# Projecting all heads' values in one stage ahead of the head loop

## The edit

The values of all heads (three groups of attention values, 4 x 128 columns each, and 4 x 256 columns of the linear attention's) are projected in five blocks of 512 weight columns, in one stage in the first head at tick 24: activations stationary, 512 weight columns moving, tokens on partitions. ScalarE evicts each 128x512 tile, and it is stored in DRAM; each head loads its values from there in the order in which its units take them. The transposes of the attention's values and VectorE's copies after them go. A head keeps its 432 ticks, but has 13 slabs: steps run at one a tick up to tick 72, and at two in three ticks after it. Gate slabs move to other places and rows, and the loop over the heads is written out instead of being a loop of the program. The ticks of the attention and of the linear attention are the same numbers as before.

```diff
-    SLOTS = 18
+    SLOTS = 13
+    TICKS, LEAD = 432, 72
+    COLS = 512
+    VBLOCKS = (3 * H * P + H * DV) // COLS
+    def steps_to(tick):
+        return tick if tick <= LEAD else LEAD + (tick - LEAD) * (24 * SLOTS - LEAD) // (TICKS - LEAD)
...
-        Z_OF = [0, 1, 2, 3, 4, 5, 0, 1, 2, 3, 4, 5, 0, 1, 2, 3, 4, 5]
+        Z_OF = [0, 1, 3, 4, 0, 1, 3, 4, 5, 2, 1, 2, 3]
...
+            def load_gv(h, e):
+                src = val_d[3 + h // 2][640 * e:640 * e + 640, (h % 2) * DV:(h % 2) * DV + DV]
+                pool.dma_start(VALUE_ROWS[e], src.rearrange("(n p) v -> p n v", p=P)).then_inc(gv_loaded, 16)
+            for i in range(VBLOCKS * NT):
+                blk, tile = divmod(i, NT)
+                pool.wait_ge(val_evac, VAL_EVAC + i + 1)
+                pool.sem_inc(pool_passed, 1)
+                pool.dma_start(val_d[blk][tile * P:tile * P + P, :], val_out[:, i % 5, :]).then_inc(val_stored[i % 5], 16)
...
+            def values_tile(i):
+                blk, tile = divmod(i, NT)
+                out, tok = bank[3 + i % 5][:], slice(tile * P, tile * P + P)
+                if i >= 5:
+                    pe.wait_ge(val_evac, VAL_EVAC + i - 4)
+                for k in range(KT):
...
+                    wh, wl = val_hi[blk % 2][:, k, :], val_lo[blk % 2][:, k, :]
+                    nc.tensor.matmul(out, act_hi[:, k, tok], wh, start=k == 0, stop=False, skip_group_check=True)
+                    nc.tensor.matmul(out, act_hi[:, k, tok], wl, start=False, stop=False, skip_group_check=True)
+                    mm = nc.tensor.matmul(out, act_lo[:, k, tok], wh, start=False, stop=k == KT - 1, skip_group_check=True)
+                mm.then_inc(val_done, 1)
...
-                for i in {9: (0,), 10: (1,), 14: (2,)}.get(tau, ()):
...
-                    for m in range(4 * i, min(4 * i + 4, BLK)):
-                        mm = nc.tensor.transpose(bank[6 if i == 1 else 5][:, (m % 4) * P:(m % 4 + 1) * P],
-                                                 vz[:, m * P:m * P + P], ident[:])
-                    mm.then_inc(vt_done, 1)
...
             for h in range(H):
-                for tick in range(24 * SLOTS):
-                    t, c, k = tick // 24, tick % 24 // 8, tick % 8
...
+                for tick in range(TICKS):
+                    if h == 0 and tick == 24:
+                        for i in range(VBLOCKS * NT):
+                            values_tile(i)
+                    for s in range(steps_to(tick), steps_to(tick + 1)):
+                        t, c, k = s // 24, s % 24 // 8, s % 8
...
-                        mm = steps((N_HEAD + t) % 2, c, k, k + 1, KT, act_hi, act_lo)
+                        mm = steps(w_slot(N_HEAD + t + h * SLOTS), c, k, k + 1, KT, act_hi, act_lo)
```

More of the change, by code:

```diff
@@ L93, in slab_chunks, with tick_of @@
         return 3 * n
+    def steps_to(tick):
+        return tick if tick <= LEAD else LEAD + (tick - LEAD) * (24 * SLOTS - LEAD) // (TICKS - LEAD)
+    def tick_of(step):
+        return next(v for v in range(TICKS) if steps_to(v + 1) > step)
+    assert steps_to(TICKS) == 24 * SLOTS
+    EVACUATED = {tick_of(8 * q + 7) + 1: divmod(q, 3) for q in range(3 * SLOTS)}
+    SPLIT = {tick_of(24 * t) + 1: t for t in range(SLOTS)}
     with ExitStack() as ctx:
@@ L128, in encoder @@
         x_in = at("x_in", [P, NT, 1024], F32, O_WORK)
+        val_hi = [at(f"val_hi{b}", [P, KT, COLS], FR, O_WORK + r * ROW) for b, r in enumerate((10, 1))]
+        val_lo = [at(f"val_lo{b}", [P, KT, COLS], FR, O_WORK + r * ROW + 16384) for b, r in enumerate((10, 1))]
+        val_raw = [at(f"val_raw{b}", [P, KT, COLS], F32, O_WORK + r * ROW + 16384) for b, r in enumerate((10, 1))]
+        val_out = at("val_out", [P, 5, COLS], F32, O_WORK + 8 * ROW)
         x_sq = at("x_sq", [P, 1024], F32, O_WORK + 8 * ROW)
@@ L184, in encoder @@
         bias_b = at("bias_b", [P, P], F32, shared + 5120)
+        const_tmp = at("const_tmp", [P, 640], F32, shared + 2048)
         amat = at("amat", [P, 2, P], F32, shared)
@@ L236, in encoder @@
         unused_d = dram("unused_scratch", [D])
+        val_d = [dram(f"values{b}_scratch", [T, COLS]) for b in range(VBLOCKS)]
         x1_d = dram("x1_scratch", [D, T])
@@ L282, in encoder @@
         sq_made, sq_folded = sem("sq_made"), sem("sq_folded")
-        vt_done, vn_ready = sem("vt_done"), sem("vn_ready")
+        v_loaded = [sem(f"v_loaded{g}", 0) for g in range(3)]
+        gv_loaded = sem("gv_loaded", 0)
         scores_done, max_done, exp_done = sem("scores_done"), sem("max_done"), sem("exp_done")
@@ L315, in encoder @@
         first_loaded = sem("first_loaded", 0)
+        val_high, val_low, val_done, val_evac = x_high, x_low, x_tr, x_sumsq
+        VAL_HIGH, VAL_LOW, VAL_DONE, VAL_EVAC = 3 * KT, 3 * KT, 3 * KT, 7
         h_ready, xs_sum, xs_high, xs_low = sem("h_ready"), sem("xs_sum"), sem("xs_high"), sem("xs_low")
@@ L332, in encoder @@
         x1_back = [g_loaded, xn_loaded[0], xn_loaded[1], ob_stored]
-        X1_BACK = (32 * KT, 16 * KT, 16 * KT, 16 * H)
+        VAL_STORED = 16 * VBLOCKS * NT // 5
+        X1_BACK = (VAL_STORED + 32 * KT, VAL_STORED + 16 * KT, VAL_STORED + 16 * KT, 16 * H)
         p_loaded, p_tr, p_high, p_low = sem("p_loaded", 0), sem("p_tr"), sem("p_high"), sem("p_low")
+        val_loaded = [raw_loaded, [first_loaded, first_loaded]]
+        RAW_LOADED, FIRST_LOADED, X1_STORED = 16 * ((VBLOCKS + 1) // 2), 32 * (VBLOCKS // 2), (VAL_STORED, 0)
+        val_stored = [p_loaded, xn_loaded[0], xn_loaded[1], g_loaded, x1_stored[0]]
         pg_sig, pp_done, y_ready, yt_done, yt_read, y_stored = (
@@ L467, in encoder @@
         T_CW, T_COMBINE = 269, 283
[L468 to L471, removed]
+        V_LOADS = (6, 6, 4)
         T_GLA, GSTEP = 352, 6
@@ L737, in _, with load_values @@
             sp.wait_ge(primed, 2)
-            with sp.Fori(0, H) as h:
+            def load_values(b):
+                c = C_AV + COLS * b if b < 3 else C_GV + COLS * (b - 3)
+                if b == 1:
+                    sp.wait_ge(x_tr, 3 * KT)
+                    sp.sem_inc(sp_passed, 1)
+                elif b > 1:
+                    sp.wait_ge(val_done, VAL_DONE + NT * (b - 1))
+                    sp.sem_inc(sp_passed, 1)
+                for e in range(2):
+                    k = slice(HALF_K * e, HALF_K * e + HALF_K)
+                    sp.dma_start(val_raw[b % 2][:, k, :], w_in[:, k, c:c + COLS]).then_inc(val_loaded[b % 2][e], 16)
+            for h in range(H):
                 n = N_HEAD + h * SLOTS
@@ L741, in _ @@
                 for g in range(3):
-                    cols += [C_AK + g * H * P + h * P, C_AQ + g * H * P + h * P, C_AV + g * H * P + h * P]
-                cols += [C_GK + h * DK, C_GQ + h * DK, C_GV + h * DV, C_GV + P + h * DV, C_GG + h * DV, C_GG + P + h * DV]
-                cols += [C_GATE + j * P + h * (3 * P) for j in range(3)]
+                    cols += [C_AK + g * H * P + h * P, C_AQ + g * H * P + h * P]
+                gates = [C_GATE + j * P + h * (3 * P) for j in range(3)]
+                cols += [C_GK + h * DK, C_GQ + h * DK, gates[0], gates[1], C_GG + h * DV, C_GG + P + h * DV, gates[2]]
                 for t, c in enumerate(cols):
[L746 to L750, removed]
+                    load(n + t, w_in[:, :, c:c + P])
+                    if h == 0 and t == 0:
+                        load_values(0)
+                    if h == 0 and t == 2:
+                        for b in range(1, VBLOCKS):
+                            load_values(b)
             for j in range(REST):
@@ L875, in _ @@
                 pool.sem_inc(pool_passed, 1)
-            iot = ar[:, 11, 0:256]
-            neg = ar[:, 11, 256:512]
+            iot = const_tmp[:, 0:256]
+            neg = const_tmp[:, 256:512]
             def distance(first):
@@ L921, in _ @@
                 pool.sem_inc(pool_passed, 1)
-            m = ar[:, 11, 512:640]
+            m = const_tmp[:, 512:640]
             nc.gpsimd.memset(m, 1.0).then_inc(pool_own, 1)
@@ L937, in store_gate, with gate_rows @@
                 pool.dma_start(gate_d[rows, :], zrow).then_inc(stored, 16)
+            def gate_rows(h, j):
+                return slice((3 * h + j) * P, (3 * h + j + 1) * P)
             def store_stats(h, g):
@@ L955, in store_stats, with load_v @@
                         pool.dma_start(dst, src).then_inc(stat_stored, 16)
-            start = own.base + own.n
-            with pool.Fori(0, H) as h:
-                own.enter(h, 2)
+            def load_v(h, g):
+                into = z[:, 3 * (g % 2) + 2, :].rearrange("p (m d) -> p m d", d=P)
+                src = val_d[g][:, h * P:h * P + P]
+                s, p = src[0:TS, :], src[TS:T, :]
+                if g == 0:
+                    sv, pv = (t.rearrange("(m e l) d -> e l m d", e=2, l=64) for t in (s, p))
+                    todo = [(into[64:P, 0:8, :], sv[0]), (into[0:64, 1:8, :], sv[1][:, 0:7, :]), (into[0:64, 0:1, :], sv[1][:, 7:8, :]),
```

(216 more changed lines are left out.)

45 lines of the change are left out of this document (15 added, 30 removed).

## The computation

```python
h = rms_norm(x, norm_mix_g)
z = h @ w_in                       # one projection, columns split:
gq, gk, gv, gg, gaf, gab, aq, ak, av, gate_a, gate_b = jnp.split(z, ...)
# branch A: chunked linear attention of 4 heads (keys 128, values gv 256 wide), two directions
# branch B: dilated attention, 3 groups x 4 heads, all 128 wide, values av
o_g, lse_g = dilated_group(qa[:, :, gi], ka[:, :, gi], va[:, :, gi], ...)
merged = sigmoid(gate_a) * (o_a @ w_branch_a) + sigmoid(gate_b) * (o_att @ w_branch_b)
x = x + merged @ w_out             # then the MLP and the last gated branch
```

## The kernel as it stood

| | before |
|---|---|
| time, median of 3 | 2551.32 us (2551.09 to 2553.78) |
| span of the profiled execution | 2554.1 us |
| PE busy (matmuls) | 2527.9 us, 99% |
| DVE busy | 1570.7 us, 61% |
| ACT busy | 1091.4 us, 43% |
| share of the chain that ended last | PE 95%, DVE 2%, DMA 1% |
| granted TensorE clock, 0 to 1400 us | 1.00 in each stretch of 50 us |
| PE busy in 50 us stretches of the head loop | 50.00, but for 48.27 from 350 to 400 |

### One profiled run, no edit

One profiled execution on the slowest core, in us unless ns is written; L12 is line 12 of the kernel. 1 busy time (PEld: TensorE's weight loads), 2 busy tenths in 40 slices (PEclk: granted clock), 3 DMA queues, 4 the chain that ended last, 5 costly groups with the idle time before them and its releaser, 6 DMA issues.

```text
span 2554.1 us, 40693 instructions
## 1 busy us (share of the span) xinstructions
PE 2527.9 (99%) x15579; PEld 2330.5 (91%) x15579; DVE 1570.7 (61%) x2308; ACT 1091.4 (43%) x1762; POOL 238.9 (9%) x397
## 2 busy tenths in 40 slices
PE   7999999999999999999999999999999999999999
PEld 6889888898888988889888888899999999999998
DVE  5545454563554644546433353988888777677988
ACT  5554245441544424544343343633333333333664
POOL 4001000100001000010010011011111210000000
PEclk9999999999999999999999999999999999999999
DMA  3122121221212212122162233144444762543203
GB/s 118 34 26 74 46 75 26 35 75 36 76 34 35 75 46 65 34 32 78 48 253 102 99 113 115 53 162 143 136 133 146 277 230 90 169 141 108 88 1 91
DMA packets 197514, 237.49 MB, mean 93 GB/s; under 512 B 13928, under 2 KB 168112, under 8 KB 197328
## 3 DMA queue, kind: packets, MB, share of 16 engines
q0 software_dynamic: 33808, 136.16, 16.9%
q1 hardware_dynamic: 161664, 98.33, 13.6%
q10 hardware_dynamic: 1856, 0.53, 0.1%
HBM read 169.78 MB, written 65.02 MB: 92 GB/s over the span
## 4 chain that ended last, share of the span: by engine, by line
PE 95%; DVE 2%; DMA 1%; issue 1%; ACT 0%; SPq 0%; POOL 0%; DVEq 0%; ACTq 0%
PE banks L1189 16%; PE banks L1191 16%; PE banks L1190 16%; PE banks L1602 6%; PE banks L1604 6%; PE banks L1603 6%; PE banks L1525 4%; PE banks L1526 4%; PE banks L1527 4%; PE banks L1293 2%; PE banks L1431 2%; PE banks L1430 2%; PE banks L1432 2%; PE banks L1272 1%; PE banks L1404 1%; PE banks L1388 1%
## 5 line engine op out<-in xcount | busy, mean ns | idle before, releaser
L1189 PE MATMUL banks<-act_hi,w_hi 128*128 128x512 f32 (+1 forms) x2016 | 735.5, 365 | 2.5 <-DVE w_lo L2263 2.5
L1191 PE MATMUL banks<-act_hi,w_lo 128*128 128x512 f32 (+1 forms) x2016 | 716.0, 355 | 0.0
L1190 PE MATMUL banks<-act_lo,w_hi 128*128 128x512 f32 (+1 forms) x2016 | 715.1, 355 | 0.0
L1191 PEld LDWEIGHTS banks<-act_hi,w_lo 128*128 128x128 f32 x2016 | 380.8, 189 | 54.8
L1189 PEld LDWEIGHTS banks<-act_hi,w_hi 128*128 128x128 f32 x2016 | 381.6, 189 | 51.3 <-DVE w_lo L2263 3.1
L1190 PEld LDWEIGHTS banks<-act_lo,w_hi 128*128 128x128 f32 x2016 | 382.1, 190 | 48.0
L1602 PE MATMUL banks<-op,ring 128*128 128x320 f32 x1088 | 338.2, 311 | 3.9 <-issue 3.9
L1604 PE MATMUL banks<-op,ring 128*128 128x320 f32 x1088 | 337.1, 310 | 0.0
L1603 PE MATMUL banks<-op,ring 128*128 128x320 f32 x1088 | 337.1, 310 | 0.0
L1893 ACT ACTIVATE work<-banks 128x512 f32<-128x512 f32 (+4 forms) x204 | 101.1, 502 | 277.6 <-PE banks L1191 277.1
L1602 PEld LDWEIGHTS banks<-op,ring 128*128 128x128 f32 x1088 | 204.8, 188 | 4.6 <-issue 4.6
(11 more groups left out here) (382 smaller groups left out, 4818.7 us busy)
## 6 DMA issues: line engine op xcount, KB each, us to landing
w_raw<-in_w_in_dram SPq DMA_DIRECT2D x76, 512.0 KB
operand_scratch<-work POOLq DMA_DIRECT2D x112, 320.0 KB, 2.7
op_f<-operand_scratch POOLq DMA_DIRECT2D x28, 1280.0 KB, 6.7
w_raw<-in_w_mlp_dram SPq DMA_DIRECT2D x48, 512.0 KB, 5.7
work<-gate_scratch POOLq DMA_DIRECT2D x16, 640.0 KB, 5.4
gate_scratch<-work POOLq DMA_DIRECT2D x15, 640.0 KB, 3.3
raw<-in_w_mlp_dram SPq DMA_DIRECT2D x16, 512.0 KB, 5.8
work<-weight_scratch POOLq DMA_DIRECT2D x12, 640.0 KB, 6.0
```

Source lines behind the costliest of these rows:

```text
L1189: nc.tensor.matmul(out, wh, rh, start=first and k == 0, stop=False, skip_group_check=True)
L1190: nc.tensor.matmul(out, wh, rl, start=False, stop=False, skip_group_check=True)
L1191: mm = nc.tensor.matmul(out, wl, rh, start=False, stop=k == kt - 1, skip_group_check=True)
```

## On the chip

The edit cost 5.8% of the run time.

The changed kernel takes 2699.32 us (median of 4 runs, 2698.2 to 2701.32) against 2551.23 us: a ratio of 1.058, with a 95% interval of 1.0565 to 1.0595. It is 148 us slower; 2620 us, at most 2665, was forecast.

The account below looks back on a forecast made before the run. TensorE was taken to bound the kernel where the change acts: 2551 us, less 21 saved, plus 100 of new waiting over four heads, gives 2630; a little off for neighbours makes 2620 us, range 2575 to 2665.

Parts of the forecast that it names:

- The saving of 21 us on TensorE: Values as 1200 matmuls of 512 columns instead of slabs and 256-column matmuls: about 8 us; 120 transposes gone: 13 us more.
- The waits: In the head loop, thinned filler from tick 72 leaves TensorE waiting 10 and 15 us per head; four heads: 100 us.
- two chains of VectorE and ScalarE: Sums of squares to normalized keys and queries, and decay projections to decays; both keep their length while ticks thin.
- Before the units' first scores: Wait for normalized keys and queries: 3.8 us in two units of a head, 2.1 in the first, 10 per head.
- the chain ahead of the linear attention: Decay projections (tick 268) to result needed at tick 348: 80 thinned ticks hold 32.5 us; 15 us of waiting per head.
- such neighbours: Neighbours said to get less in the way; a little taken off the 2630 us sum, giving 2620 us.
- The sum: Whole kernel: 2551 - 21 + 100 = 2630 us, before a little was taken off.
- The strongest way to the other side: Chains wait for ticks and have hidden slack, so only the saving is left: 2530 us; faster by over 0.2% given 0.08.

## Review

### Why the forecast of slower was right, and its size wrong

The main cause: the change takes matmul work out of a head loop whose other work needs it as cover. With 13 slabs (128 weight columns against all tokens each) in the 432 ticks of a head instead of 18, TensorE reaches fixed points of the program before VectorE and ScalarE do, stands still for 107 us in all, and after most of its longer waits runs at half clock for some microseconds (granted clock 0.50), which costs another 49 us. With spare matmuls in the place of the removed ones the waits and the half clock were gone and the time was 2807.2 us, of which 276 us were the spare matmuls: without waits the change would have been worth 21 us.

The forecast's points, one by one:

- **The saving of 21 us on TensorE: right.** The value stage ran 272 us (273 forecast), and the run with every tick filled by spare matmuls gives 2807.2 - 276 = 2531 us against 2552.2, 21 us less.
- **The waits: right in mechanism, and near in their total partly by luck.** The forecast set the length of two chains of VectorE and ScalarE against the thinned filler beside them. 100 us were forecast and 107 measured. Before the units' first scores: 39 forecast, 43.1 measured (twelve waits of 3.5 to 3.7 us; the first unit of a head, for which 2.1 was forecast, waits as long as the others). In the chain ahead of the linear attention: 60 forecast, 48.6 measured: 34.8 at its end, and 13.8 (the other 0.7 of the 14.5 was there at the start-up before, too) in its middle, for a weight split that stands behind VectorE's combination. Most of the 11 us less is the half clock again: it slowed the filler between these two waits by some 9 us. Not forecast were 9.0 us before the output norm and 7.9 us of short waits in the attention blocks; these 17 us make up for the 11. The forecast had taken 10 us off its sum for such neighbours, which no row supported.
- **The sum: wrong, and this is the step that failed.** "2551 - 21 + 100" prices every matmul at the full clock, which was granted in every stretch before (1.00). TensorE hardly stood still there: in the head loop its longest wait was 1.7 us. In the changed kernel, after a wait of 3.66 us, the granted clock was 0.50 and 512-column matmuls started 0.43 us apart instead of 0.23, until some 6 us after the wait's end. Summed over the head loop in stretches of half a microsecond, (1 - granted clock) x busy time of TensorE is 49.3 us. That term was missing; with the measured waits but without it the sum would be 2551 - 21 + 107 = 2637 us, inside the forecast's 2575 to 2665. With matmuls put into the waits, so that TensorE did not stand still, the clock stayed at 0.999 and the kernel took 2664.1 us, 35 less than without them, though it did more.
- **What is left.** -21 + 107 + 49 makes 135 of 148 us; 13 us are in no idle row. Some 10 of them are seen in the distance from one matmul's start to the next, with idle rows and half clock taken out: small matmuls of the attention and the linear attention that both kernels have take that much longer in the changed one (the scores of 192 columns 0.187 us each against 0.151, the attention's values 0.118 against 0.110), and with every tick filled they are back at 0.155 and 0.108. They are probably waits that do not show as idle, since a 512-column matmul counts as busy 0.39 us but the next one can start after 0.23; that was not tested.
- **The strongest way to the other side, that the chains have slack: wrong.** They had next to none. With the same filler dense at the chains and thinner elsewhere (2646.8 us) the waits before the scores and the linear attention all but went, but 42 us of waits stood in the attention blocks instead of 8. In neither distribution that was tried did 13 slabs cover what 18 had covered.

On the share of the page: VectorE's 61% of the span looked like room for a loop that is a quarter shorter. But it is an average; ahead of the linear attention VectorE works without a pause for over 30 us, and a shorter cover there turns into waiting one for one.

### What to carry to other kernels

Matmuls that fill the time of other engines' chains are not free to take out: before moving them to a stage of their own, measure each chain from its releasing matmul to the one that needs it, and compare that with the filler that stays between the two. Price a wait of TensorE twice, its length and the half-clock stretch that can follow it (here 49 us behind 107 us of waits), unless that stretch itself falls ahead of another wait. If a wait cannot be removed, idle matmuls in it can be worth their time (35 us here).

### What the runs showed of the hardware that was not expected

The clock fell after waits as short as 2.24 us, but not after each of them. Stretches of 4 us of the changed kernel around the output norm of the first head, whose matmul comes at 585.11 us after such a wait, and of the third head, where it comes at 1137.74 us after one of the same length: stretch, its length, busy us of PE, PEld, DVE, ACT and POOL (and counts), granted clock of TensorE, DMA share, GB/s.

```profile
580.00:584.00 4.00, 2.87 (x16) 2.32 (x14) 3.90 (x4) 3.97 (x5) 0.00 (x0) 1.00 0.00 0
584.00:588.00 4.00, 2.89 (x16) 2.79 (x17) 3.93 (x3) 3.08 (x5) 0.00 (x0) 0.81 0.00 0
588.00:592.00 4.00, 4.00 (x18) 3.43 (x17) 3.90 (x4) 3.71 (x4) 0.54 (x1) 0.76 0.02 4
592.00:596.00 4.00, 4.00 (x19) 3.33 (x18) 3.86 (x7) 0.60 (x1) 1.08 (x3) 1.00 0.40 164
...
1134.00:1138.00 4.00, 1.76 (x11) 1.44 (x10) 3.90 (x4) 3.77 (x4) 0.00 (x0) 1.00 0.00 0
1138.00:1142.00 4.00, 4.00 (x28) 3.66 (x28) 3.93 (x3) 3.28 (x5) 0.00 (x0) 1.00 0.02 4
```

Of the four waits of 2.24 us before the output norm, two were followed by the half clock and two were not. The price varied, too: after the twelve waits of 3.5 to 3.7 us ahead of the scores, half clock cost between 1.6 and 3.0 us each.

Waits and clock together, 107 and 49 us, cost about one and a half times the idle time that the trace shows. And half speed is free where TensorE would wait anyway: between the weight split and the linear attention it only made the next wait shorter, by 2.2 us a head (8.7 us; 10.9 us with matmuls in the waits and the clock at 0.999).
